# A decoder trunk step: stacked sample tokens in the K/V projection, squares on ScalarE, and a reordered final norm

### Which function is being tuned?

```python
# D_MODEL = 1024, SEQ = 512, DEC_BATCH = 8, DEC_SEQ = 8: 512 prompt and 64 sample tokens
def rmsnorm(x, g):
    xf = x.astype(jnp.float32)
    y = xf * lax.rsqrt(jnp.mean(xf * xf, axis=-1, keepdims=True) + EPS)
    return (y * g.astype(jnp.float32)).astype(x.dtype)

def trunk(x, ...):
    for li in range(DEPTH):                       # two layers
        x = x + 0.5 * swiglu_ffn(rmsnorm(x, norms[li, 0]), ffn_w_in[li, 0], ffn_w_out[li, 0])
        h = rmsnorm(x, norms[li, 1])
        ...                                       # layer 0: convolution, layer 1: dilated attention
        x = x + y
        x = x + 0.5 * swiglu_ffn(rmsnorm(x, norms[li, 2]), ffn_w_in[li, 1], ffn_w_out[li, 1])
        if li == N_A_LAYERS - 1:                  # after layer 0
            shared = (rmsnorm(x, norm_kv) @ w_kv)  # 1024 -> 3072
    return rmsnorm(x, norm_final), ...
```

### Which lines change?

1. Squares of all norms are computed by ScalarE (`square`), GpSimd only adds them up; for the final norm VectorE makes the last addition.
2. In the K/V projection ScalarE copies the high and low parts of the 64 sample tokens side by side into `hS`. The matmuls of the sample tile take this 128-column operand with the high and with the low weights (two matmuls instead of three per feature tile). The result has the high half in partitions 0 to 63 and the low half in 64 to 127; ScalarE evicts the lower half of the rows, VectorE the upper and adds.
3. In the final norm the transpositions of seven feature tiles of the first two token tiles stand ahead of the token sums; four pairs of PSUM banks are used instead of two; VectorE and ScalarE evict half of the columns each; there is an output buffer for every token tile.

The diff, without the changes of semaphore names:

```diff
@@ -269,14 +269,25 @@
...
     blk = place("blk", [P, 22, BLK])
+    rstd_at = at[0]
     rstd = place("rstd", [P, 2, HALF])
...
     ones = place("ones", [P, P])
+    ta_at = at[0]
     ta = place("ta", [P, 2, HALF])
...
     rstdT = place("rstdT", [P, 8])
+    keep = at[0]
+    at[0] = rstd_at
+    hSa = place("hSa", [P, 4, P], f32r)
+    at[0] = ta_at
+    hSb = place("hSb", [P, 4, P], f32r)
+    at[0] = keep
+    hS = (hSa, hSb)
     void = place("void", [P, 2])
@@ -375,8 +386,8 @@
...
     at[0] = H0
-    yg, yst = place("yg", [P, KD, 2, HALF]), place("yst", [P, 2, D])
-    assert at[0] <= H0 + 2 * KD * TOK * 4
+    yg, yst = place("yg", [P, KD, 2, HALF]), place("yst", [P, TT, D])
+    assert at[0] <= w_at + 4 * BLK * 4
@@ -745,15 +756,13 @@
...
         for t in range(TT):
-            sp.wait_ge(S["y_ready"], t + 1)
-            out = S[f"y_out{t % 2}"]
+            sp.wait_ge(S["y_low"], t + 1)
+            sp.wait_ge(S["y_high"], t + 1)
             if t < 4:
-                sp.dma_start(O["y_prompt"][0, t * P:(t + 1) * P, :], yst[:, t % 2, :]).then_inc(out, 16)
-            else:
-                sp.dma_start(O["y_sample"].rearrange("b t n -> (b t) n"), yst[0:SMP, t % 2, :]
-                             ).then_inc(out, 16)
-        sp.wait_ge(S["y_out0"], 16 * 3)
-        sp.wait_ge(S["y_out1"], 16 * 2)
+                sp.dma_start(O["y_prompt"][0, t * P:(t + 1) * P, :], yst[:, t, :]).then_inc(S["y_out"], 16)
+            else:
+                sp.dma_start(O["y_sample"].rearrange("b t n -> (b t) n"), yst[0:SMP, t, :]).then_inc(S["y_out"], 16)
+        sp.wait_ge(S["y_out"], 16 * TT)
@@ -768,19 +777,14 @@
...
-            for k in range(KD):
-                pool.wait_ge(S["x_ready"], KD * XV[ph] + k + 1)
-                if k == 0:
-                    me.mark(nc.gpsimd.tensor_tensor(tokens(tb), tokens(xT, k), tokens(xT, k), ALU.mult))
-                    continue
-                me.mark(nc.gpsimd.tensor_tensor(tokens(ta), tokens(xT, k), tokens(xT, k), ALU.mult))
-                me.wait()
-                add = nc.gpsimd.tensor_tensor(tokens(tb), tokens(tb), tokens(ta), ALU.add)
-                if k < KD - 1:
-                    me.mark(add)
-                    me.wait()
-                else:
-                    add.then_inc(S["sq_ready"], 1)
+            n = SQ[ph] - 1
+            for k in range(1, KD - (ph == "final")):
+                pool.wait_ge(S["sq_in"], KD * n + k + 1)
+                if k > 1:
+                    pool.wait_ge(S["sq_added"], (KD - 2) * n + k - 1)
+                nc.gpsimd.tensor_tensor(tokens(tb), tokens(tb), tokens(ta), ALU.add
+                                        ).then_inc(S["sq_added" if k < KD - 1 else "sq_ready"], 1)
@@ -898,6 +902,14 @@
...
+        def square(ph, k):
+            n = SQ[ph] - 1
+            act.wait_ge(S["x_ready"], KD * XV[ph] + k + 1)
+            if k > 1:
+                act.wait_ge(S["sq_added"], (KD - 2) * n + k - 1)
+            nc.scalar.activation(ta[:] if k else tb[:], xT[:, k], ACT.Square).then_inc(S["sq_in"], 1)
         def std(ph):
@@ -906,9 +918,8 @@
...
             act.wait_ge(S["ssT_done"], ROUNDT[ph])
-            nc.scalar.activation(rstdT[:, 0:4], ps[:, 6, 0:4], ACT.Sqrt, scale=1.0 / D, bias=eps[:, 0:1])
-            nc.scalar.activation(rstdT[0:SMP, 4:5], ps[0:SMP, 6, 4:5], ACT.Sqrt, scale=1.0 / D,
-                                 bias=eps[0:SMP, 0:1]).then_inc(S["stdT_ready"], 1)
+            nc.scalar.activation(rstdT[:, 0:TT], ps[:, 6, 0:TT], ACT.Sqrt, scale=1.0 / D, bias=eps[:, 0:1]
+                                 ).then_inc(S["stdT_ready"], 1)
@@ -1009,7 +1020,12 @@
...
                         split_high(CB[AFTER[n]] + c, c, SIZE[AFTER[n]])
-                    gain_high(AFTER[n], m)
+                    if AFTER[n] == "final":
+                        square(AFTER[n], m)
+                        gain_high(AFTER[n], m)
+                    else:
+                        gain_high(AFTER[n], m)
+                        square(AFTER[n], m)
             if g == 0:
@@ -1024,6 +1040,7 @@
...
                 term_high(0, p, k)
+                square("ffn0_in", 2 * p + k)
             for x in (1, 2, 3):
@@ -1080,6 +1097,7 @@
...
             term_high(1, p, k)
+            square("ffn1_in", m)
             for x in ((1,), (2, 3))[k]:
@@ -1088,11 +1106,24 @@
...
+        act.wait_ge(S["h_ready"], HB["kv"] + KD)
+        act.wait_ge(S["sq_ready"], SQ["kv"])
+        for x in range(2):
+            for src, c in ((hH, 0), (hL, SMP)):
+                nx = nc.scalar.copy(hS[x][:, :, c:c + SMP], src[:, 4 * x:4 * x + 4, 1, HALF - SMP:HALF].bitcast(f32))
+            nx.then_inc(S["hs_ready"], 1)
         for n in range(6):
...
                 split_high(CB["kv"] + 4 * n + 2 + s, (s + 2) % 4, SIZE["kv"] if n < 5 or s < 2 else NEXT_SIZE["kv"])
+                if s == 3:
+                    act.wait_ge(S["pe_chunk"], CB["kv"] + 4 * n + 4)
+                    act.wait_ge(S["kv_evac"], 5 * n + 5)
+                    if n >= 2:
+                        act.wait_ge(S[f"kv_out{n % 2}"], 32 * (n // 2))
+                    nc.scalar.mul(kvst[0:SMP, n % 2, 4, :], ps[SMP:P, 4, :], rstdT[SMP:P, 4:5]).then_inc(S["kv_low"], 1)
             if 1 <= n < 5:
@@ -1172,10 +1203,18 @@
...
             term_high(3, p, k)
+            square("ffn3_in", m)
             for x in ((1,), (2, 3))[k]:
...
         std_tokens("final")
+        for t in range(TT):
+            r = P if t < 4 else SMP
+            if t == 0:
+                act.wait_ge(S["y_inv"], 1)
+            act.wait_ge(S["yt"], t + 1)
+            nc.scalar.mul(yst[0:r, t, D // 2:D], ps[0:r, 2 * (t % 4) + 1, :], rstdT[0:r, t:t + 1]
+                          ).then_inc(S["y_high"], 1)
@@ -1538,18 +1577,18 @@
...
                     dve.wait_ge(S["stdT_ready"], 1)
-                    me.mark(nc.vector.reciprocal(rstdT[:, 0:4], rstdT[:, 0:4]))
-                    nc.vector.reciprocal(rstdT[0:SMP, 4:5], rstdT[0:SMP, 4:5]).then_inc(S["kv_evac"], 5)
-                    me.wait()
+                    nc.vector.reciprocal(rstdT[:, 0:TT], rstdT[:, 0:TT]).then_inc(S["kv_evac"], 5)
                     dve.wait_ge(S["kv_evac"], 5)
...
                     dve.wait_ge(S["pe_chunk"], CB["kv"] + 4 * n + 4)
-                    for t in range(TT):
-                        r = P if t < 4 else SMP
-                        nc.vector.tensor_scalar(kvst[0:r, n % 2, t, :], ps[0:r, t, :], rstdT[0:r, t:t + 1], None,
-                                                ALU.mult).then_inc(S["kv_evac"], 1)
+                    for t in range(4):
+                        nc.vector.tensor_scalar(kvst[:, n % 2, t, :], ps[:, t, :], rstdT[:, t:t + 1], None, ALU.mult
+                                                ).then_inc(S["kv_evac"], 1)
+                    dve.wait_ge(S["kv_low"], n + 1)
+                    nc.vector.scalar_tensor_tensor(kvst[0:SMP, n % 2, 4, :], ps[0:SMP, 4, :], rstdT[0:SMP, 4:5],
+                                                   kvst[0:SMP, n % 2, 4, :], ALU.mult, ALU.add).then_inc(S["kv_evac"], 1)
                 split_low(CB["kv"] + c, c % 4, SIZE["kv"] if c < 24 else NEXT_SIZE["kv"])
@@ -1690,18 +1729,18 @@
...
+        n = SQ["final"] - 1
+        dve.wait_ge(S["sq_in"], KD * n + KD)
+        dve.wait_ge(S["sq_added"], (KD - 2) * n + KD - 2)
+        nc.vector.tensor_tensor(tb[:], tb[:], ta[:], ALU.add).then_inc(S["sq_ready"], 1)
         dve.wait_ge(S["stdT_ready"], 2)
-        me.mark(nc.vector.reciprocal(rstdT[:, 0:4], rstdT[:, 0:4]))
-        me.mark(nc.vector.reciprocal(rstdT[0:SMP, 4:5], rstdT[0:SMP, 4:5]))
-        me.wait()
-        me.wait(1)
+        nc.vector.reciprocal(rstdT[:, 0:TT], rstdT[:, 0:TT]).then_inc(S["y_inv"], 1)
+        dve.wait_ge(S["y_inv"], 1)
         for t in range(TT):
...
             dve.wait_ge(S["yt"], t + 1)
-            if t >= 2:
-                dve.wait_ge(S[f"y_out{t % 2}"], 16 * (t // 2))
-            nc.vector.tensor_scalar(yst[0:r, t % 2, :], ps[0:r, 2 * (t % 2):2 * (t % 2) + 2, :].rearrange(
-                "p a b -> p (a b)"), rstdT[0:r, t:t + 1], None, ALU.mult).then_inc(S["y_ready"], 1)
+            nc.vector.tensor_scalar(yst[0:r, t, 0:D // 2], ps[0:r, 2 * (t % 4), :], rstdT[0:r, t:t + 1], None, ALU.mult
+                                    ).then_inc(S["y_low"], 1)
@@ -1729,8 +1768,9 @@
...
                 r = P if t < 4 else SMP
-                nx = nc.tensor.matmul(ps[0:r, 6, t:t + 1], t_[:, t * P:t * P + r], ones[:, 0:1], start=True, stop=True)
-            nx.then_inc(S["ssT_done"], 1)
+                nc.tensor.matmul(ps[0:r, 6, t:t + 1], t_[:, t * P:t * P + r], ones[:, 0:1], start=True, stop=True)
+            nc.tensor.matmul(ps[SMP:P, 6, 4:TT], t_[:, SEQ:TOK], ones[:, 0:1], start=True, stop=True
+                             ).then_inc(S["ssT_done"], 1)
@@ -2026,16 +2066,22 @@
...
                 for t in range(TT):
-                    r = P if t < 4 else SMP
                     if s == 0 and not first:
```

(47 more changed lines are left out.)

### Where does the old version spend its time?

How to read it: one execution, slowest core, us unless ns; L and a number is a source line. 1 busy time by engine, 2 the same in 40 slices (tenths; PEclk the granted TensorE clock), 3 DMA queues, 4 the chain that set the end, 5 groups by cost and what they waited for, 6 DMA issues and landing times.

```text
span 2422.2 us, 41099 instructions
## 1 busy us (share of the span) xinstructions
PE 2279.3 (94%) x17414; PEld 2141.6 (88%) x17414; DVE 1698.5 (70%) x2175; ACT 841.0 (35%) x1055; POOL 227.6 (9%) x210
## 2 busy tenths in 40 slices
PE   2999999979898999999998999999999968999997
PEld 1999999967488999999777999999977768999997
DVE  6895796585788957964346975985445569957963
ACT  2442343211354423432223432442145534423431
POOL 3000001301140000012000000003011131000002
PEclk9999999989899999999999999999999988999999
DMA  3353353444325435431347543532759722323321
GB/s 111 101 182 102 120 191 102 140 123 106 77 82 156 145 92 170 150 101 61 109 126 221 177 152 91 164 113 80 213 174 280 201 75 82 94 86 90 99 74 49
DMA packets 372761, 306.63 MB, mean 127 GB/s; under 512 B 13831, under 2 KB 337423, under 8 KB 371723
## 3 DMA queue, kind: packets, MB, share of 16 engines
q1 hardware_dynamic: 367451, 237.47, 34.4%
q0 software_dynamic: 5184, 67.43, 7.9%
HBM read 285.51 MB, written 70.54 MB: 147 GB/s over the span
## 4 chain that ended last, share of the span: by engine, by line
PE 85%; DVE 9%; issue 2%; ACT 2%; SPq 1%; DMA 1%; POOLq 0%; POOL 0%; DVEq 0%
PE ps L1715 30%; PE ps L1774 13%; PE ps L1776 13%; PE ps L1775 13%; PE ps L2036 2%; PE ps L2037 2%; PE ps L2038 2%; PE ps L1917 1%; PE ps L2077 1%; PE ps L2149 1%; PE ps L2125 1%; PE ps L2160 1%; DVE cT L1473 1%; DVE hlA L1253 1%; DVE rstd L1211 1%
## 5 line engine op out<-in xcount | busy, mean ns | idle before, releaser
L946 ACT CAST hlS<-blk 128x1024 fp32r<-128x1024 f32 x176 | 183.7, 1053 | 222.0 <-PE ps L1776 190.7
L1715 PE MATMUL ps<-actH,oWA 128*128 128x288 f32 x1408 | 250.2, 296 | 0.0
L1715 PE MATMUL ps<-actH,oWB 128*128 128x288 f32 x1408 | 250.1, 296 | 0.0
L1393 DVE SCALAR_TENSOR_TENSOR cs<-ps,rstd 128x576 f32<-128x576 f32 x64 | 48.4, 757 | 243.0 <-PE ps L1715 243.0
L1774 PE MATMUL ps<-tE,hlS 128*128 128x288 f32 x704 | 211.7, 301 | 6.7 <-DVE hlS L1253 3.4
L1253 DVE TENSOR_TENSOR hlS<-blk,hlS 128x1024 fp32r<-128x1024 f32 x176 | 216.9, 1236 | 1.3 <-ACT hlS L946 1.3
L1774 PE MATMUL ps<-tM,hlA 128*128 128x288 f32 x704 | 210.6, 299 | 0.0
L1775 PE MATMUL ps<-tE,hlS 128*128 128x288 f32 x704 | 210.1, 298 | 0.0
L1715 PEld LDWEIGHTS ps<-actH,oWA 128*128 128x128 f32 x1408 | 209.0, 189 | 0.9 <-DVE cs L1315 0.3
L1776 PE MATMUL ps<-tE,hlS 128*128 128x288 f32 x704 | 209.6, 298 | 0.0
L1715 PEld LDWEIGHTS ps<-actH,oWB 128*128 128x128 f32 x1408 | 208.8, 189 | 0.0
(11 more groups left out here) (245 smaller groups left out, 5523.9 us busy)
## 6 DMA issues: line engine op xcount, KB each, us to landing
blk<-in_ffn_w_in SPq DMA_DIRECT2D x352, 256.0 KB, 3.9
raws<-in_ffn_w_out SPq DMA_DIRECT2D x64, 704.0 KB, 4.6
out_kv_sample<-in_cache_kv_w POOLq DMA_DIRECT2D x8, 4064.0 KB, 16.0
out_kv_sample<-in_cache_kv_w POOLq DMA_DIRECT2D x8, 2016.0 KB, 8.2
wst<-in_conv_w_pw SPq DMA_DIRECT2D x24, 512.0 KB, 4.3
wst<-in_w_kv SPq DMA_DIRECT2D x24, 512.0 KB, 3.8
kc<-in_cache_kv_w SPq DMA_DIRECT2D x40, 256.0 KB, 8.4
uV<-ucat SPq DMA_DIRECT2D x80, 105.5 KB, 2.2
```

What stands on the lines that cost most here:

```text
L946: nc.scalar.copy(o, a).then_inc(S["f_h"], 1)
L1393: nc.vector.scalar_tensor_tensor(px[m % 2], pair(2 + m % 2), 0.5, rstd[:], ALU.mult, ALU.mult).then_inc(S["px_ready"], 1)
L1715: nx = nc.tensor.matmul(outs[t], a, b[:, t, :], start=start and first, stop=stop and b is xh and not first)
```

### How fast was the old version?

| | before |
|---|---|
| median of 3 runs | 2426.26 us (2424.32 to 2426.29) |
| profiled execution, its own time | 2424.05 us |
| its span in the profile | 2422.2 us |
| granted TensorE clock, mean | 0.979 |
| TensorE matmul busy | 2279.3 us, 94% |
| VectorE busy | 1698.5 us, 70% |
| ScalarE busy | 841.0 us, 35% |
| GpSimd busy | 227.6 us, 9% |
| DMA | 306.63 MB, mean 127 GB/s |

### What was predicted before the run?

TensorE was taken to bound the K/V projection and feed-forward stages, VectorE the start and attention output. 10.4 + 6.5 + 4 + 2 = 22.9 us less, hence 2403.4; predicted 2403.5 us, range 2397 to 2412.

### Faster or slower?

Change in run time: -1.4%.

| | before | after |
|---|---|---|
| median | 2425.29 us (2422.88 to 2426.29, 4 runs) | 2391.62 us (2387.88 to 2392.6, 4 runs) |
| ratio after to before | | 0.986, 95% interval 0.9843 to 0.9877 |
| profiled execution, its own time | 2424.05 us | 2391.93 us |
| its span | 2422.2 us | 2390.1 us |
| granted TensorE clock, mean | 0.979 | 0.984 |

The change takes 33.7 us off the median and 32.1 us off the span. The forecast was 2403.5 us (2397 to 2412): faster, but by 22.9 us only. The range is missed by 5.4 us.

What follows compares the result with a forecast made beforehand.

Steps and rivals of the forecast that it cites:

- Squares: 4 us at the start and 2 in the attention output: Before the first products and in the attention output: multiplications leaving GpSimd free VectorE, net 4 us and 2 us less.
- The feed-forward stages gain nothing, TensorE sets the pace there: Feed-forward stages: TensorE sets the pace and ScalarE is mostly idle, so nothing is gained.
- The K/V projection: Shared K/V projection: 24 chunks lose two matmuls each, 10.9 us, copies hold the first chunk some 0.5 us; 10.4 taken.
- The final norm: At the end: earlier transpositions, halved evictions without store waits, last eviction near 2412 instead of 2418.85; 6.5 us less.
- The strongest way to a slower kernel: 56 ScalarE squares delay weight casts TensorE needs; all 40 us on the path would give 2443 us; slower: chance 0.02.

### Why was the prediction wrong in size, and right in sign and mechanism?

The kernel went from 2425.3 to 2391.6 us, 33.7 us less, where 22.9 were forecast. The main cause of the outcome is the move of the squares from GpSimd to ScalarE, which freed VectorE: with that move alone the kernel took 16.9 us less (ratio 0.9936), with the stacked sample tokens alone 9.1 us less (0.997), with the new final norm alone 6.4 us less (0.9976). The three sum to 32.4 us; they add up within the scatter of the runs.

**"Squares: 4 us at the start and 2 in the attention output" was the step that failed, by its size.** The term was 6 us, and the squares alone brought 16.9. The mechanism was named: a subtraction of VectorE takes 1.65 us beside GpSimd and 0.45 us alone. It was confirmed. With GpSimd multiplying into a spare buffer again, the changed kernel lost 14.6 us; with as much GpSimd time spent on fills, which read nothing, it lost none that is clear of the noise (2391.4 us); with GpSimd's additions cut to two columns, which leaves the sums incomplete, it won another 12.0 us by the medians. But the term was estimated and not added up from the rows. At the start the two traces, laid side by side, give: the subtractions for the first weight blocks from 6.67 to 4.01 us (2.7), the four short operations of the first pair of tiles from 5.26 to 1.58 (3.7), of the second and third from about 5.3 to 2.8 each (5.0), less 2.3 us that the last pair loses on ScalarE's squares and their waits for an addition. That is 9.1 us, and TensorE's products of the last pair started 9.1 us sooner (52.96 instead of 62.03 us). In the attention output 4.1 us were gained instead of 2; the rows of that stage were not added up.

**The second pointwise convolution was left out.** It gained 3.15 us and the forecast had nothing there. With the squares moved alone it gained the same 3.2 us, so this gain belongs to them too. Long operations of VectorE stand in it in the trace before, and the chain of waits goes through them from 683 to 723 us; the forecast costed the start and the attention output and passed this stage over. VectorE's timeline before, and the same place after:

```profile
683.64 2.04 DVE L1192 TENSOR_TENSOR wHL<-wst,wHL 128x1024 fp32r<-128x1024 f32 x1 [0.26 <-ACT wHL L890]
685.61 1.67 DVE L1236 TENSOR_TENSOR hW<-hM,hW 128x288 f32<-128x288 f32 x1
```

```profile
674.62 1.23 DVE L1231 TENSOR_TENSOR wHL<-wst,wHL 128x1024 fp32r<-128x1024 f32 x1 [0.26 <-ACT wHL L894]
675.76 0.45 DVE L1275 TENSOR_TENSOR hW<-hM,hW 128x288 f32<-128x288 f32 x1
676.13 1.69 DVE L1276 TENSOR_TENSOR hM<-hM,hW 128x288 f32<-128x288 f32 x1
```

GpSimd's addition still makes one operation long there.

**"The feed-forward stages gain nothing, TensorE sets the pace there" was right:** nothing in ffn1 (0.1 us lost), 0.3 in ffn3, with the squares of their norms on ScalarE all the same.

**The K/V projection was right:** 48 matmuls of 0.227 us less; 10.4 us forecast, 10.4 gained. A chunk went from 6.82 to 6.36 us. The copies that stack the tokens hold the first chunk by 0.2 us instead of 0.5.

**The final norm was right within 1 us, in part by luck:** 6.5 forecast, 7.4 gained. Its two parts were both set too low, with opposite signs. The last eviction was to end about 6.9 us sooner (2412 instead of 2418.85), and counted from the last x tile it ended 9.7 us sooner. The stores behind it were left 0.4 us to cost more, and they cost 2.3: the end comes 5.6 us behind the last eviction instead of 3.4. The chain to the first eviction is 3.6 us shorter and the stretch from there to the end 3.8 us. TensorE's clock, of which the forecast says nothing, varied here without moving the end. The 26 transpositions behind the token sums took 3.06 us at a granted clock of 1.00 in the changed kernel and 4.72 us at a mean of 0.64 in three variants of it with the same final norm (spare multiplications, fills or short additions on GpSimd), and all four ends are equally long within 0.1 us.

**The strongest way to a slower kernel did not come about.** ScalarE was to be held up by 40 us of squares. Its busy time went up by 40.1 us (841.0 to 881.1), and what it cost shows at the last pair of tiles at the start, the 2.3 us above, where 1.5 were forecast. In the later stages the chain of waits after passes through single squares of 0.6 to 0.7 us, at 710, 1944, 1954, 1965 and 2378 us, and those stages still gain.

**What stays open:** the traces lose 2.1 us between 1325 and 1960 us, in ffn2 and the attention, where next to nothing is changed. The kernel with the final norm alone, which is the old kernel up to its last norm, loses 2.4 us in the same stretch against the same profile, and the five other profiled kernels 1.4 to 2.9 us. So it belongs, as far as can be seen, to the one profiled execution of before that all are compared with, and not to the change; which wait differs was not followed up. The kernel with the final norm alone also loses 0.6 us in each of the two stretches before 676 us, where it is the old kernel, so a stage of a single trace is good to about 1 us. The 3.3 us that the kernel with spare multiplications lost between 87 and 676 us are more than that, and stay unexplained.

The Trainium skill, "SBUF — State Buffer", section "Who interferes with whom", says that a VectorE instruction with two SBUF inputs contends with a GpSimd instruction that reads SBUF and not with one that only writes it; its section "SBUF: two separate sides" says that whichever starts first blocks the other for its whole length. The runs agree on each point: a 288-column subtraction took 0.8 to 1.7 us where a multiplication or an addition of GpSimd was under way as it started, and 0.45 us beside a fill. Where the subtraction started first, it kept its 0.45 us (36.45 us in the trace after, GpSimd's addition at 36.73).

### What carries over to other kernels?

Before an operation is left on GpSimd because GpSimd is idle, look at what VectorE does meanwhile: a GpSimd instruction that reads SBUF can cost VectorE up to about its own length in every stage where VectorE works on two SBUF inputs, which here was worth 16.9 us for 56 squares of 1.15 us. Price such a change by listing every long row beside its short twin, stage by stage, over the whole chain of waits, and not by one pair of rows and a guess. High and low parts of an operand that fills only half the columns of the array can be put side by side, so that three products cost two.

### What did the runs show of the hardware that was not expected?

- VectorE waits until GpSimd's instruction ends: a 288-column subtraction of 0.45 us that started while a multiplication or addition of GpSimd (1.15 to 1.5 us) was under way ended 0.3 us behind it and took 0.8 to 1.7 us, and it took 0.45 us beside three fills of 1.84 us in all. It goes the other way too: GpSimd's addition took 1.41 us beside VectorE's copies from PSUM in the trace after, and up to 2.28 us beside VectorE's subtractions in the trace before.
- The same wait did not always leave TensorE the same clock. Behind a long stretch at a granted clock of 1.00 and a wait of 1.62 us, the 26 transpositions of the final norm ran at 1.00 in the changed kernel (3.06 us) and fell to 0.50 for part of their time in three others with the same final norm (4.72 us, mean 0.64). Behind a wait of 2.9 us, in one kernel, they took 5.76 us. What decided between the two levels was not tested.
- Once no eviction waits for a store, the stores overlap: the four stores of 512 KB land 3.8 us after their issue (median) instead of 2.6, and yet the end comes 3.8 us sooner, counted from the first eviction. Transpositions 1.7 us slower, by the clock, did not move that end.
